# Differential attention: the cached-key products of both maps side by side, and another order of VectorE's work

### What is the reference?

```python
keys = jnp.concatenate([ck.reshape(B, Lc, DIFF_HEADS, 2, DIFF_HEAD_DIM).astype(k.dtype), k], axis=1)
vals = jnp.concatenate([cv.astype(v.dtype), v], axis=1)
...
def block(qi):
    s = jnp.einsum("bqhmd,bkhmd->bhmqk", qi, k).astype(jnp.float32) * scale
    p = jax.nn.softmax(s, axis=-1)
    a = p[:, :, 0] - lam * p[:, :, 1]
    return jnp.einsum("bhqk,bkhe->bqhe", a.astype(v.dtype), v)
...
o = rms_norm(o, subln_g) * (1.0 - lam_init)
```

### Which lines change?

In TensorE's scores the cached keys of both maps are now multiplied next to each other, on different halves of the rows, after the latent products of map 0. As the product of map 1 is written to bank 5, TensorE waits there for both exponentials of the step before (`a.e` at 2n, where the scores of map 0 wait for 2n - 1 ahead of their latent products). The scores of map 1 keep their latent products alone. On VectorE a pass took mix, both maxima, output row, squares; it now takes the maximum of map 0, mix, output row, the maximum of map 1, squares.

```diff
                     for c in (0, 256):
                         mm(ps[:, 3 * m, c:c + 256], own, kTa[near, h, c:c + 256],
                            start=True, stop=True, tile_position=(64 * m, 0))
-                        mm(ps[:, 3 * m + 1, c:c + 256], other, kTs[h % 2][far, c:c + 256],
-                           start=True, stop=True, tile_position=(64 - 64 * m, 0))
-                    mm(ps[:, 3 * m + 2, 0:P], own, ckT[near, h, :],
-                       start=True, stop=True, tile_position=(64 * m, 0)).then_inc(s("a.s"), 1)
+                        i = mm(ps[:, 3 * m + 1, c:c + 256], other, kTs[h % 2][far, c:c + 256],
+                               start=True, stop=True, tile_position=(64 - 64 * m, 0))
+                    if m:
+                        i.then_inc(s("a.s"), 1)
+                    else:
+                        if n:
+                            pe.wait_ge(*at("a.e", 2 * n))
+                        mm(ps[:, 5, 0:P], qTa[far, h, q * P:(q + 1) * P], ckT[far, h, :],
+                           start=True, stop=True, tile_position=(64, 0))
+                        mm(ps[:, 2, 0:P], own, ckT[near, h, :],
+                           start=True, stop=True, tile_position=(0, 0)).then_inc(s("a.s"), 1)
...
-                def maxima(n):
+                def maxima(n, maps=range(2)):
...
-                    for m in range(2):
+                    for m in maps:
...
                 for n, (h, q) in enumerate(steps):
+                    if n + 2 < len(steps):
+                        maxima(n + 2, (0,))
                     if n + 1 < len(steps):
                         mix(n + 1)
-                    if n + 2 < len(steps):
-                        maxima(n + 2)
-                    if n + 3 == len(steps):
-                        dve.sem_inc(s("m1.big_free"), 1)
                     dve.wait_ge(*at("a.pv", n + 1))
                     if q == 0 and h >= 2:
                         dve.wait_ge(*at("a.tev", head_tev[h - 2]))
                     o = ohs[h % 2]
                     r = (n % 4) * 8 + 6
                     ts(o[:, q, :], ps[:, 7, 0:P], gstf[:, r:r + 1], None, ALU.mult).then_inc(s("a.oev"), 1)
+                    if n + 2 < len(steps):
+                        maxima(n + 2, (1,))
+                    if n + 3 == len(steps):
+                        dve.sem_inc(s("m1.big_free"), 1)
```

### What does the profiler show before the change?

One profiled execution on the slowest core, in us unless ns is written; L12 is line 12 of the kernel. 1 busy time (PEld: TensorE's weight loads), 2 busy tenths in 40 slices (PEclk: granted clock), 3 DMA queues, 4 the chain that ended last, 5 costly groups with the idle time before them and its releaser, 6 DMA issues. The chain is left out here.

```text
span 3644.5 us, 53056 instructions
## 1 busy us (share of the span) xinstructions
PE 3431.3 (94%) x21752; PEld 2713.4 (74%) x21752; DVE 1967.9 (54%) x4472; ACT 800.1 (22%) x1867; POOL 603.8 (17%) x714
## 2 busy tenths in 40 slices
PE   6999999888979999999989999999997999999995
PEld 2347554776459999999955446888844999999995
DVE  5653364896355445555323674888724555444442
ACT  2121200221121111111131004666612111111112
POOL 0120000031002222222200000111110122222221
PEclk9999999999979999999999999999998999999998
DMA  9840120423328888889840112000122688888885
GB/s 362 324 163 24 46 98 26 165 83 141 121 79 302 294 291 290 291 294 308 278 140 24 46 46 64 18 19 19 50 108 101 208 306 295 292 297 309 294 283 202
DMA packets 296244, 647.28 MB, mean 178 GB/s; under 512 B 12333, under 2 KB 28097, under 8 KB 294338
## 3 DMA queue, kind: packets, MB, share of 16 engines
q1 hardware_dynamic: 244546, 508.14, 38.3%
q0 software_dynamic: 51456, 135.75, 12.8%
HBM read 580.53 MB, written 57.02 MB: 175 GB/s over the span
## 5 line engine op out<-in xcount | busy, mean ns | idle before, releaser
L1429 PE MATMUL ps<-big,ring 128*128 128x144 f32 x8192 | 1029.3, 287 | 4.9 <-ACT big L1904 4.9
L1429 PEld LDWEIGHTS ps<-big,ring 128*128 128x128 f32 x8192 | 1012.9, 190 | 13.4 <-issue 12.7
L1453 PE MATMUL ps<-big,ring 128*128 128x144 f32 x4096 | 508.3, 286 | 0.0
L1453 PEld LDWEIGHTS ps<-big,ring 128*128 128x128 f32 x4096 | 504.6, 190 | 0.0
L2700 DVE TENSOR_TENSOR big<-big,ps 128x144 f32<-128x144 f32 x256 | 77.9, 304 | 431.6 <-ACT big L1917 428.1
L1917 ACT ACTIVATE big<-ps 128x144 f32<-128x144 f32 x256 | 74.5, 291 | 955.3 <-PE ps L1429 955.3
L1288 PE MATMUL ps<-ring,yT 128*128 128x512 f32 x576 | 252.9, 596 | 7.8 <-DVE yT L2470 3.5
L1042 PE MATMUL ps<-ring 128*128 128x512 f32 x576 | 250.2, 592 | 0.0
L782 POOL DMA_INDIRECT x_res<-big,yT x120 | 189.2, 1577 | 328.1 <-DVE big L2671 300.7
L1288 PEld LDWEIGHTS ps<-ring,yT 128*128 128x128 f32 x576 | 108.4, 191 | 138.9 <-issue 130.1
L743 POOL DMA_INDIRECT big<-x_gathered,yT x120 | 117.9, 983 | 553.7 <-issue 396.4
(11 more groups left out here) (465 smaller groups left out, 4549.7 us busy)
## 6 DMA issues: line engine op xcount, KB each, us to landing
ring<-in_moe_wg SPq DMA_DIRECT2D x64, 2048.0 KB, 10.1
ring<-in_moe_wu SPq DMA_DIRECT2D x64, 2048.0 KB, 13.2
ring<-in_moe_wd SPq DMA_DIRECT2D x64, 2048.0 KB, 11.3
ring<-in_w_mod SPq DMA_DIRECT2D x24, 2048.0 KB, 18.5
big<-aff_t POOLq DMA_DIRECT2D x30, 512.0 KB, 4.1
ring<-in_w_in_even SPq DMA_DIRECT2D x7, 2048.0 KB, 8.2
ring<-in_w_in_odd SPq DMA_DIRECT2D x6, 2048.0 KB, 7.8
big<-x_res POOLq DMA_DIRECT2D x24, 512.0 KB, 8.1
```

The costliest lines, as they stand in the source:

```text
L1429: last_mm = mm(ps[:, 3 + f % 2, g * CAP:(g + 1) * CAP], w[u - n0][:, k, c * P:(c + 1) * P], xsT[b][:, k, :], start=k == 0, stop=k == DK - 1)
L1453: last_mm = mm(ps[:, 5 + d % 2, 0:CAP], w[4 + d // 4][:, k, (d % 4) * P:(d % 4 + 1) * P], hid[:, k, :], start=k == 0, stop=k == DK - 1)
```

### How long did it take before?

| | |
|---|---|
| Time, median of 3 runs | 3648.01 us (3644.61 to 3653.26) |
| The profiled execution's own time | 3646.32 us |
| Its span | 3644.5 us |
| TensorE busy over the span | 3431.3 us (94%) |
| VectorE busy | 1967.9 us (54%) |
| ScalarE busy | 800.1 us (22%) |
| Attention, 2235 to 2632 us of the span | 397 us |
| TensorE, VectorE, ScalarE busy in it | 381.9, 331.2, 256.9 us |
| Mean granted TensorE clock in it | 0.99 of full speed |

### What was expected?

It took a new ring of waits through TensorE, VectorE and ScalarE as the bound: 7.9 us a step against 5.85, about 125 us over some 62 steps, less about 8 at head changes, giving 3765 us, range 3735 to 3790.

### Did it help?

Run time went up by 4.6%.

The kernel with the change takes 3818.41 us, median of 4 runs (3813.55 to 3822.55), against 3650.6 us before on the same chip: a ratio of 1.0462, 95% interval 1.0442 to 1.0481, so slower by about 168 us. That lies above the range of 3735 to 3790 us. The span of the profiled execution grew from 3644.5 to 3816.9 us, by 172 us. A turning is TensorE's turning of a step's mixed rows; its start marks the step. From the first turning to the third last, 61 steps from turning to turning, the kernel before took 378.3 us (2246.78 to 2625.07), and the kernel with the change takes 543.3 us (2249.23 to 2792.50). These 165 us are nearly all of it.

A forecast was written before the change was run, and what follows sets the result against it.

The forecast's parts named there:

- a ring of waits that contains the product with the values: Across TensorE, VectorE and ScalarE: the change adds this ring, 7.9 us a turn against a step of 5.85.
- 117 were forecast: Whole kernel: about 125 us more over some 62 steps, less about 8 us at the head changes.
- The length of the ring: One turn of the new ring, added from rows of the trace before: 7.9 us, against 5.85.
- each part: Ring terms: cached pair 0.36 us, turning through values 4.36, to output row 0.11, row 0.35, maximum 1.31, release 0.1, exponential 1.31.
- neither the maxima nor the exponentials waited for the values product before: VectorE and ScalarE before the change: no wait for the product with the values; no size given.
- the sum: The ring's terms, taken from rows of the trace before, added up to 7.9 us a step.
- The ring's cost: Attention steps: 7.9 us against 5.85, about 125 us over some 62 steps, about 117 after the head changes.
- 8 for work at the changes of head: Head changes: their extra work, which lengthened a step, partly falls into TensorE's new idle time, taking off about 8 us.
- TensorE alone set the pace before: Regular step before: TensorE's scores start again after 5.85 us; VectorE's maxima and ScalarE's exponentials run beside it.
- 13 us could be won: TensorE: one cached-key product of two leaves each step, some 0.2 us, 13 over 64 steps if nothing else moved.

### Why was the prediction right in direction and too low?

The main cause is as forecast: the change closes a ring of waits that contains the product with the values. The second exponential of one step has to end before TensorE's pair of cached-key products of the next; behind that pair stand, in TensorE's order, the turning of the mixed rows, the scores of map 1 (the second scores) and the product with the values; VectorE's output row waits for the values; the maximum of map 1 now stands behind the output row; and the next second exponential waits for that maximum. A regular step went from 5.85 to 7.90 us at TensorE's full clock, and to about 9.5 us in the steps in which the clock fell. The kernel became 168 us slower, where 117 were forecast.

- The length of the ring was forecast as 7.9 us from durations before the change. It measured 7.90 us, output row to output row, and each part came within 0.11 us of its forecast. That step held.
- It was said that neither the maxima nor the exponentials waited for the values product before. That is too strong: by the kernel's order on VectorE, the maxima already stood behind the output row of three steps earlier. But that ring advances two steps in one turn, and VectorE's waits for the values were 28.7 us in all. With the change the maximum of map 1 stands behind the output row of two steps earlier, and one turn advances a single step.
- It takes both parts to close the whole ring. With TensorE's pairing alone the kernel took 3649.49 us, ratio 0.9992 (0.9983 to 1.0002). With VectorE's order alone it took 3704.5 us, 53 us more, at 6.67 us a step, as the ring then leaves out the turning, which stands ahead of TensorE's wait. With the whole change and only the maximum of map 1 moved ahead of the output row it took 3668.59 us, 17 us more than before.
- The step that failed is the sum's silence on TensorE's clock: the terms were all taken at full clock, as the trace before showed it (0.99). In the ring TensorE stands idle about 2.0 us in every step, and the granted clock over the attention fell to 0.89; of 61 steps, counted from turning to turning, 26 were regular steps of about 9.5 us, at a clock of 0.82 in the one read. In such a step products stood 0.43 us apart instead of 0.21 for a part of it, that is at 1.2 instead of 2.4 GHz. With that idle time filled by products that nobody needs, the clock was 1.00, all regular steps took 7.90 us, and the kernel took 3771.3 us, about 47 us less than the change as it was. The Trainium skill, "TensorE: Matmul & The Clock Gate", section "HAM oscillation — how this bites in real kernels", tells of a kernel in which waits that return with every turn of a loop make the clock fall again and again. This trace agrees in part: the clock went 1.00, 0.82, 1.00 over three successive steps, but here the waits were for ScalarE and not for DMA, of 2.0 us, and the clock did not fall in every turn.
- The ring's cost was put at 117 us: 125 for the steps, less 8 for work at the changes of head that would fall into TensorE's idle time. With the clock held up in this way the kernel took 120 us more than before, but that the two figures agree is partly luck. In the 61 steps alone the ring cost 110.3 us (488.6 against 378.3), where 61 times 2.05 is 125, so that about 15 us came back, not 8; the rest of the 120 lies outside these steps and was not traced to a cause. Two steps around a change of head were about 2.7 us longer than two regular ones before (14.4 against 11.7), but 1.0 us with the clock held up (16.8 against 15.8). GpSimd's scaling of a head seems to be a part of that. Before, in the head looked at, one small VectorE operation beside it took 1.96 us instead of 0.22, and TensorE's scores later waited 1.67 us. In the change, in the head looked at, its 1.90 us begin in a wait of VectorE, and the output row and the maximum beside the rest take their usual 0.35 and 1.35 us. The Trainium skill, "GPSIMD Engine Reference", section "Key points", says that GpSimd shares its SBUF interfaces with VectorE; the row of 1.96 us beside GpSimd's 1.90 agrees, but no run here tried it by itself.
- It was said that TensorE alone set the pace before, and so that 13 us could be won if it had less to do. That is half of it: with the pair alone TensorE had one product less in each step, and the step stayed at 5.85 us, because mix, two maxima and the second exponential form a ring of 5.85 us on VectorE and ScalarE. Two limits stood level, and shortening one of them brought nothing.

So of the 168 us about 120 stay with the clock held up, the ring less what the changes of head gave back, and about 47 are the clock's; in the 61 steps alone it is 110 and 55. Why some steps keep the full clock after the same idle time and others do not was not tried, and stays open.

### What carries over to other kernels?

When an operation moves behind another in one engine's order, follow its consumers around all engines until you are back at it: a ring that was open may close, and its length, added from the durations of the trace before, is the new step if it is the longest ring and one turn advances one step. Then look at what TensorE does in the new idle time; if it stands still in every turn, allow for products at half the clock in a part of the steps; the trace before, at a clock of 0.99, did not show that price, which was 55 us in 61 steps here. Before shortening the busiest engine, check whether another ring has the same length, for then nothing is won: here the kernel took 3649.49 us with one product less in each step, against 3651.62.

### What did the runs show of the hardware that was not expected?

TensorE lost its full clock in steps in which it had only waited about 2.0 us at a time and was busy for the rest: 5.92 us of products in a step of 7.91 at full clock, and 26 of 61 steps took about 9.5 us. With waits of 0.75 us a step (VectorE's new order alone) the attention's clock was 0.98, and with waits of about 0.5 us (the change with the maximum of map 1 ahead of the output row) 1.00. Giving TensorE three needless products in each step's wait made the changed kernel about 47 us faster.
